# Two reorderings around stick-breaking attention: output products ahead of the output projection, and operand splits ahead of the softplus steps

**Profiler page.** The page is one execution under the profiler, slowest core; times in us unless marked ns, Lnnn a source line. Parts: engine busy times, 40 slices in busy tenths (PEclk is TensorE's granted clock), DMA queues, the critical chain, the costliest instruction groups (busy, mean ns, idle before and its releaser), DMA issues.

```text
span 1276.8 us, 25597 instructions
## 1 busy us (share of the span) xinstructions
PE 1218.4 (95%) x9661; PEld 1179.2 (92%) x9661; DVE 860.8 (67%) x1295; ACT 666.1 (52%) x999; POOL 40.1 (3%) x59
## 2 busy tenths in 40 slices
PE   5989999999999999999799999999999888999996
PEld 5989879999999999999788899999999888999996
DVE  5897665798756777765676536666455969766443
ACT  6443435756534666654546325656344685666431
POOL 1001220200000000000100000000000000000000
PEclk9999999999999999999899999999999989999999
DMA  5455333466653566566433205555565435565661
GB/s 198 131 169 167 109 100 116 133 219 185 177 163 131 150 189 190 181 186 189 137 115 117 100 34 165 168 177 170 177 177 171 147 100 177 180 187 181 184 184 61
DMA packets 56761, 197.54 MB, mean 155 GB/s; under 512 B 7136, under 2 KB 9440, under 8 KB 56560
## 3 DMA queue, kind: packets, MB, share of 16 engines
q1 hardware_dynamic: 54144, 194.01, 49.4%
q10 hardware_dynamic: 2544, 2.51, 0.6%
HBM read 195.45 MB, written 1.05 MB: 154 GB/s over the span
## 4 chain that ended last, share of the span: by engine, by line
PE 80%; DVE 13%; ACT 4%; issue 2%; DMA 1%; SPq 0%; DVEq 0%; ACTq 0%
PE acc L420 22%; PE acc L422 22%; PE acc L421 22%; DVE wlo L1389 4%; PE acc L465 2%; PE acc L466 2%; PE acc L467 2%; ACT whi L964 2%; PE mix L549 1%; DVE xc L1593 1%; DVE uu L1921 1%; DMA raw<-w 1%; PE mix L711 1%; PE mix L692 1%; PE mix L791 1%
## 5 line engine op out<-in xcount | busy, mean ns | idle before, releaser
L964 ACT ACTIVATE whi<-raw 128x1024 fp32r<-128x1024 f32 x368 | 387.8, 1057 | 433.6 <-PE acc L422 373.8
L1389 DVE TENSOR_TENSOR wlo<-raw,whi 128x1024 fp32r<-128x1024 f32 x368 | 449.2, 1223 | 217.0 <-ACT whi L964 216.7
L420 PE MATMUL acc<-xh,whi 128*128 128x256 f32 (+1 forms) x1664 | 478.3, 287 | 25.0 <-DVE xl L1396 21.6
L421 PE MATMUL acc<-xl,whi 128*128 128x256 f32 (+1 forms) x1664 | 474.8, 285 | 0.0
L422 PE MATMUL acc<-xh,wlo 128*128 128x256 f32 (+1 forms) x1664 | 474.2, 285 | 0.0
L420 PEld LDWEIGHTS acc<-xh,whi 128*128 128x128 f32 x1664 | 317.2, 191 | 30.9 <-DVE wlo L1389 17.9
L422 PEld LDWEIGHTS acc<-xh,wlo 128*128 128x128 f32 x1664 | 317.6, 191 | 0.0
L421 PEld LDWEIGHTS acc<-xl,whi 128*128 128x128 f32 x1664 | 316.0, 190 | 0.2
L421 PE MATMUL acc<-hl,whi 128*128 128x256 f32 (+1 forms) x688 | 195.5, 284 | 0.0
L420 PE MATMUL acc<-hh,whi 128*128 128x256 f32 (+1 forms) x688 | 195.0, 283 | 0.0
L422 PE MATMUL acc<-hh,wlo 128*128 128x256 f32 (+1 forms) x688 | 194.7, 283 | 0.0
(11 more groups left out here) (327 smaller groups left out, 1440.7 us busy)
## 6 DMA issues: line engine op xcount, KB each, us to landing
raw<-w SPq DMA_DIRECT2D x368, 512.0 KB, 3.6
hT<-xT ACTq DMA_DIRECT2D x1, 1024.0 KB, 10.5
mem<-memT ACTq DMA_DIRECT2D x1, 1024.0 KB, 5.8
out<-hT SPq DMA_DIRECT2D x8, 128.0 KB, 2.0
xdt<-wsmall ACTq DMA_DIRECT2D x1, 192.0 KB, 10.6
pr<-par ACTq DMA_DIRECT2D x1, 114.0 KB, 10.2
hT<-metaT ACTq DMA_DIRECT2D x1, 64.0 KB, 12.4
bcn<-wa ACTq DMA_DIRECT2D x1, 32.0 KB, 10.2
```

The lines of the kernel that those rows point to most:

```text
L420: nc.tensor.matmul(dst, whi[:, slot, n, :], rh, start=first, stop=False)
L421: nc.tensor.matmul(dst, whi[:, slot, n, :], rl, start=False, stop=False)
L964: act.activation(whi[:, j, :, :].rearrange("p k c -> p (k c)"), raw[:, j, :], ACT.Copy)\
L1389: dve.tensor_tensor(wlo[:, j, :, :].rearrange("p k c -> p (k c)"), raw[:, j, :], whi[:, j, :, :].rearrange("p k c -> p (k c)").bitcast(F32 ...
```

**Timings so far.**

- median of 3 runs: 1278.49 us (1278.47 to 1278.51)
- the profiled execution: 1278.51 us, span 1276.8 us
- busy TensorE / VectorE / ScalarE: 95% / 67% / 52%
- mean granted TensorE clock: 0.985
- `softp` (L1815), VectorE: 957 ns mean, 9 times
- `softl` (L1820), VectorE: 954 ns mean, 9 times
- `softh` (L1217), ScalarE: 846 ns mean, 9 times
- `wlo` (L1389), VectorE / `whi` (L964), ScalarE: 1223 ns / 1057 ns mean, 368 times each

**Reference program.**

```python
def _sb_block(q_blk, k, v, q_pos):
    ...
    z = jnp.einsum('bhqd,bhkd->bhqk', q_blk, k).astype(jnp.float32) * (SB_HEAD_DIM ** -0.5)
    causal = k_pos[None, :] < q_pos[:, None]
    log_keep = jnp.where(causal, -jax.nn.softplus(z), 0.0)
    after = lax.cumsum(log_keep, axis=3, reverse=True) - log_keep
    w = jnp.where(causal, jnp.exp(jax.nn.log_sigmoid(z) + after), 0.0)
    return jnp.einsum('bhqk,bhkd->bhqd', w.astype(v.dtype), v)
...
    return o @ w_o
```

**Change tried.** It has two parts. First, `sb_out(6)`, `sb_out(7)` and `tail_out(1)` are issued on TensorE straight after the last value units, ahead of all of the output projection; before, blocks 0 to 5 of its first two units stood between. The waits on `evacuated[m]` inside the four projection units are gone, since those products wait on the same banks. Second, in pair iterations 2 to 7, ScalarE splits unit 2m (`sqk_hi(2m)`) ahead of `soft_hi(m-2)` instead of behind it, and VectorE does `query_rows(2m)` ahead of `soft_sum(m-2)` and `key_rows(2m+1)` ahead of `soft_lo(m-2)`, each evacuation with the `wlo` split that belongs to it. The work is the same.

```diff
--- before.py
+++ after.py
@@ -859,28 +859,21 @@
             sb_out(5)
             tail_out(0)
             token_pair("sv", 6, xh, xl, tiles2)
-
-
-            u0 = UNITS["so"][0]
-
-            def so_part(m, first, stop):
-                pe.wait_ge(lo_ready, u0 + m + 1)
-                pe.wait_ge(evacuated[m], OUTS["so"] // 4)
-                pe.wait_ge(yl_ready, 40 if first else 37)
-                for k in range(first, stop):
-                    last = products(acc[:, m, 0:T2], (u0 + m) % 4, k, yh[:, k, :], yl[:, k, :], k == 0, k == KB - 1)
-                if first:
-                    last.then_inc(unit_done, 1)
-
-            so_part(0, 0, 6)
-            so_part(1, 0, 6)
             sb_out(6)
             sb_out(7)
             tail_out(1)
-            so_part(2, 0, 6)
-            so_part(3, 0, 6)
-            for m in range(4):
-                so_part(m, 6, KB)
+
+
+            u0 = UNITS["so"][0]
+            for first, stop in ((0, 6), (6, KB)):
+                for m in range(4):
+                    if first == 0:
+                        pe.wait_ge(lo_ready, u0 + m + 1)
+                    pe.wait_ge(yl_ready, 40 if first else 37)
+                    for k in range(first, stop):
+                        last = products(acc[:, m, 0:T2], (u0 + m) % 4, k, yh[:, k, :], yl[:, k, :], k == 0, k == KB - 1)
+                    if first:
+                        last.then_inc(unit_done, 1)
             for m in range(4, KB):
                 unit("so", m, m % 4, yh, yl, T2)
 
@@ -1231,9 +1224,9 @@
                     soft_terms(m - 2)
                 if m >= 3:
                     weights(m - 3)
+                sqk_hi(2 * m)
                 if m >= 2:
                     soft_hi(m - 2)
-                sqk_hi(2 * m)
                 sqk_hi(2 * m + 1)
             for m in range(PAIRS, PAIRS + 3):
                 soft_terms(m - 2)
@@ -1832,11 +1825,12 @@
             for m in range(PAIRS):
                 if m >= 2:
                     soft_abs(m - 2)
-                    soft_sum(m - 2)
                 query_rows(2 * m)
                 if m >= 2:
+                    soft_sum(m - 2)
+                key_rows(2 * m + 1)
+                if m >= 2:
                     soft_lo(m - 2)
-                key_rows(2 * m + 1)
             for m in range(PAIRS, PAIRS + 3):
                 soft_abs(m - 2)
                 soft_sum(m - 2)
```

**Estimate beforehand.** A loop through VectorE and ScalarE, not the nearly full TensorE, was taken to pace the pair iterations. 1278.5 + 12 (new waiting for softl) + 1.3 (exposed evacuation) = 1291.8 us; predicted 1292 us, between 1287 and 1301.

**Outcome.** The edit cost 1.8% of the run time.

The changed kernel takes 1300.91 us (median of 6 runs) against 1278.48 us: the ratio is 1.018, with a 95% interval of 1.0168 to 1.0194, so it is slower by 22.4 us. The forecast had the direction right and put the time at 1292 us. The median lies at the top edge of its range (1287 to 1301 us); the ratio, laid on the 1278.49 us of the kernel before, gives 1301.5 us, just above it. One of the six runs took 1989.42 us at a granted clock of 0.556; the ratio leaves it out, and without it the median is 1300.86 us.

A forecast was written before the change was run, and what follows sets the result against it.

The forecast's parts named there:

- a loop through VectorE and ScalarE: Pair iterations: this loop, not TensorE, sets the pace at 9.17 us; the second part lengthens it by some 1.95 us.
- seven steps: Pair loop, behind unit 2m's end, in series: whi, wlo, softp, softh, whi, wlo, softl; 7.30 us.
- The length of the changed iteration: Pair loop: 4.06 us to unit 2m's end plus 7.30 makes 11.36, about 11.1 us after overlap.
- The extra of iteration 2: Pair iteration 2: grows by about 2.3 us, where iterations 3 to 7 take the growth in full.
- The granted clock: TensorE after the longer gaps: a falling clock would add time; no size given, the range leans upwards.
- The evacuation ahead of the output products: First part: TensorE stands for the exposed evacuation of the last value units, some 1.3 us, with nothing won.
- The way to a faster time: Pair loop: earlier whi ends VectorE's 1.04 us wait and TensorE's 3.0 us; 1276.8 us, chance 0.04 for over 0.2% faster.

**Why the prediction had the direction right and the size too small.**

The forecast was a loss of 13.5 us (1292 us, the sum being 1291.8): 12 us because the pair iterations grow by 1.95 us each, all of it new waiting of TensorE, and 1.3 us because the output products now wait for an evacuation. Measured were 22.4 us.

The main cause is VectorE's new order in the pair loop. It runs the evacuations and splits of units 2m and 2m+1 ahead of `softp` and `softl`. The split of a unit overwrites the slot that TensorE reads for a unit of the running iteration, so it can't start before that unit is finished, 4.3 us into the iteration; and TensorE begins the next iteration only once `softl` is ready. The two splits, each a `whi` on ScalarE and a `wlo` on VectorE, now lie in series in this loop. TensorE's waits for `softl` went from 3.0 to 17.5 us, and an iteration from 9.17 to 11.61 us at full clock. One iteration of the changed kernel, timelines of VectorE and ScalarE, with the start of the next at 698.27:

```profile
686.52 0.95 DVE L1802 TENSOR_SCALAR sp<-mix 128x768 uint32<-128x768 uint32 x1
690.91 0.91 DVE L1789 SCALAR_TENSOR_TENSOR sqd<-acc,rstd 64x272 f32<-64x272 f32 x2 [3.44 <-PE acc L422]
692.06 1.22 DVE L1382 TENSOR_TENSOR wlo<-raw,whi 128x1024 fp32r<-128x1024 f32 x1 [0.24 <-ACT whi L957]
693.31 0.96 DVE L1808 SCALAR_TENSOR_TENSOR softp<-mix,sp 128x768 f32<-128x768 f32 x1
...
696.12 1.22 DVE L1382 TENSOR_TENSOR wlo<-raw,whi 128x1024 fp32r<-128x1024 f32 x1 [1.51 <-ACT whi L957]
697.27 0.95 DVE L1813 TENSOR_TENSOR softl<-softp,softh 128x768 fp32r<-128x768 f32 x1
...
690.97 1.06 ACT L957 ACTIVATE whi<-raw 128x1024 fp32r<-128x1024 f32 x1 [1.04 <-PE acc L422]
694.30 0.84 ACT L1210 ACTIVATE softh<-softp 128x768 fp32r<-128x768 f32 x1 [2.28 <-DVE softp L1808]
695.05 1.04 ACT L957 ACTIVATE whi<-raw 128x1024 fp32r<-128x1024 f32 x1
```

VectorE stands idle for 3.44 us until TensorE's unit is done, although `softp` could have been computed in the second half of that time: its inputs were ready when ScalarE's Ln ended at 689.23. ScalarE stands 2.28 us until `softp` arrives. It is VectorE's half and not ScalarE's: with ScalarE's order changed alone the kernel got faster, 1274.2 against 1277.9 us. With `softl` alone moved back ahead of the evacuation of the key unit the loss fell to 6.5 us. VectorE's half alone can't be run, since VectorE and ScalarE would then wait for each other.

Point by point:

- That the second part lengthens a loop through VectorE and ScalarE, and by which seven steps: right. All of them stand in the rows above in the order that was given.
- The length of the changed iteration: forecast 11.1 us, measured 11.61 at full clock. The plain sum of 4.06 us and seven durations was 11.36, and the forecast took about a quarter of a microsecond off for overlap, where a quarter had to be added. Two steps do start before the one ahead of them on their engine has ended (`whi` at 695.05 behind `softh`, `softl` at 697.27 behind `wlo`), which takes off 0.16 us. But each other step started later than the one that it waited for had ended, by 0.42 us in all. The largest of these, 0.25 us, is the first: the 4.06 us of the forecast are the start of TensorE's next unit, and `whi` started 690.97 - 686.66 = 4.31 us into the iteration. Over five iterations this mis-sized term is 2.5 us. The extra of iteration 2 was right (2.3 forecast, 2.2 measured).
- The granted clock: this is the step that failed, the largest term missing. It was named as a reason for the range to lean upwards, and was given nothing in the sum. It fell to 1.2 GHz behind four of six stops of 2.87 to 3.17 us and took 1.54 us each time, 6.2 us together, since the products that follow a stop are those on which ScalarE's and VectorE's next split waits. With the stops filled by useless products the five iterations took 11.64 us each, and the whole was 6 us shorter. So about 6 of the 22 us are the clock behind the stops. In the profiled execution 1.5 of them came back behind the loop, where the clock stood at the lower level for a shorter time than before. The Trainium skill says in "TensorE: Matmul & The Clock Gate", section "Part 1: The HAM clock gate", that "the default state is throttled, and activity releases the throttle"; the traces agree in part, with a clock of 0.66 over the 5 us behind four of the six empty stops, 1.00 behind the other two, and 1.00 behind all the filled ones.
- The evacuation ahead of the output products: forecast 1.3 us, 1.4 in the trace, 1.51 between milestones. The first part alone measured +2.9 us (1.8 to 4.0). The wait accounts for half of it; the other 1.3 us arose 300 us later, around a stretch of 8 us with the granted clock at 0.57 instead of 1.00. The run with ScalarE's order alone has such a stretch too, so whether the first part has a share in it stays open.
- The way to a faster time, in which the earlier `whi` ends VectorE's wait of 1.04 us and with it TensorE's waits: the mechanism is real and was worth 3.8 us where 3.0 were forecast, but it is that of ScalarE's half alone. VectorE's half hides it.

In sum, by the traces: 2.2 us of iteration 2, 12.2 us of chain in five iterations (5 x 2.44), 6.2 us of clock, 1.5 us of the first part, and 1.5 us given back behind the loop, 20.6 of the 20.7 us between the two profiled executions. The medians are 22.4 us apart.

**What to carry to other kernels.**

When a step is moved behind another in an engine's program order, ask what that other one waits for: a split or an evacuation that waits for the products of the running iteration drags everything behind it to that moment, and if the next iteration waits for the last of it, each such step is paid in full in every iteration. Treat each engine's order apart: here the same reordering was worth 3.8 us on ScalarE alone, and VectorE's share, on top of it, cost over 20 (by the difference of the runs: 1300.9 - 1274.2 = 26.7 us, less 2.9 for the first part). A stop of TensorE has two prices, its length and the clock behind it; where the work behind the stop is on the chain as well, count both.

**What the runs showed of the hardware beyond what was expected.**

Stops of 2.87 us, all alike, brought the clock down in three cases and left it up in two (behind 686.66 and 724.56 us), and that of 3.17 us brought it down; none of the six stops of 1.09 to 1.13 us did in the run with `softl` moved back ahead of the evacuation of the key unit, and none of the six of 0.43 to 0.72 us that the filling products left. A stop isn't needed for a fall, though: in the kernel before, TensorE was busy for all of the 20 us from 720 to 740 us, and the clock still stood at 0.5 from 729 to 735 us, from 3 to 4 us into the 48 products of 128x32 that run back to back from 725.25 us. The price of a fall can be read from single products. TensorE's timeline of the changed kernel, behind the first stop:

```profile
663.01 0.43 PE L421 MATMUL acc<-xl,whi 128*128 128x272 f32 x1
663.24 0.43 PE L422 MATMUL acc<-xh,wlo 128*128 128x272 f32 x1
...
665.94 0.29 PE L420 MATMUL acc<-xh,whi 128*128 128x272 f32 x1
666.07 0.29 PE L421 MATMUL acc<-xl,whi 128*128 128x272 f32 x1
```

At the lower level one product of 128x272 started 0.23 us behind the last, at the upper one 0.13. Fifteen products, those from 661.42 to 664.60 us, ran at the lower level, and 15 x 0.10 = 1.5 us is what the iteration grew by.
